# Waiting unit behind the norm, HGRN outputs inside the gate unit, and products of constants in waits of TensorE

**Profile.** The page is one execution under the profiler, slowest core; times in us unless marked ns, Lnnn a source line. Parts: engine busy times, 40 slices in busy tenths (PEclk is TensorE's granted clock), DMA queues, the critical chain, the costliest instruction groups (busy, mean ns, idle before and its releaser), DMA issues.

```text
span 2714.5 us, 41733 instructions
## 1 busy us (share of the span) xinstructions
PE 2625.8 (97%) x16341; PEld 2357.3 (87%) x16341; DVE 1778.2 (66%) x2175; ACT 1390.2 (51%) x1931; POOL 254.2 (9%) x387
## 2 busy tenths in 40 slices
PE   7889999899999999999999899999999999999998
PEld 6879989799988998888889788888988888898887
DVE  6858855565566776666666666666666666677665
ACT  4654446543554655545445554554554454565543
POOL 4221011200100112000001100000010000022000
PEclk8989989899999999999999999999999999999999
DMA  9639944275555544555554355555555555553553
GB/s 367 217 113 362 346 145 133 93 257 186 180 203 195 164 141 137 201 190 190 185 190 159 125 192 193 172 203 195 181 193 186 196 183 187 169 163 126 185 185 124
DMA packets 349405, 509.59 MB, mean 188 GB/s; under 512 B 9413, under 2 KB 302364, under 8 KB 345180
## 3 DMA queue, kind: packets, MB, share of 16 engines
q1 hardware_dynamic: 344080, 494.89, 53.1%
q0 software_dynamic: 4384, 12.00, 1.2%
q10 hardware_dynamic: 812, 0.91, 0.1%
HBM read 505.93 MB, written 1.84 MB: 187 GB/s over the span
## 4 chain that ended last, share of the span: by engine, by line
PE 84%; DVE 7%; ACT 4%; issue 2%; DMA 1%; POOL 1%; DVEq 0%; ACTq 0%
PE B L637 19%; PE B L638 10%; PE Y L600 9%; PE Y L602 9%; PE Y L601 9%; PE B L600 7%; PE B L601 7%; PE B L602 7%; ACT w_hi L1419 2%; DVE M L1977 1%; DVE w_lo L1967 1%; DMA raw<-in_w_in 1%; ACT junk L1430 1%; ACT h_both L1485 1%; PE B L962 1%
## 5 line engine op out<-in xcount | busy, mean ns | idle before, releaser
L1967 DVE TENSOR_TENSOR w_lo<-raw,w_hi 128x2048 fp32r<-128x2048 f32 (+1 forms) x409 | 930.1, 2274 | 248.8 <-ACT w_hi L1419 248.8
L1419 ACT ACTIVATE w_hi<-raw 128x2048 fp32r<-128x2048 f32 (+1 forms) x425 | 804.3, 1895 | 445.0 <-PE B L638 259.0
L637 PE MATMUL B<-h_both,w_hi 128*128 128x512 f32 x2304 | 806.6, 393 | 0.0
L638 PE MATMUL B<-h_both,w_lo 128*128 128x256 f32 x2304 | 647.7, 281 | 0.0
L637 PEld LDWEIGHTS B<-h_both,w_hi 128*128 128x128 f32 x2304 | 432.7, 188 | 95.2
L638 PEld LDWEIGHTS B<-h_both,w_lo 128*128 128x128 f32 x2304 | 433.4, 188 | 2.7
L600 PE MATMUL B<-h_both,w_hi 128*128 128x256 f32 x1356 | 386.3, 285 | 1.0 <-DVE w_lo L1967 0.7
L601 PE MATMUL B<-h_both,w_hi 128*128 128x256 f32 x1356 | 383.3, 283 | 0.0
L602 PE MATMUL B<-h_both,w_lo 128*128 128x256 f32 x1356 | 383.1, 283 | 0.0
L1977 DVE TENSOR_TENSOR xn<-B,xn 128x256 f32<-128x256 f32 (+1 forms) x296 | 114.3, 426 | 345.6 <-ACT xn L1424 337.5
L600 PE MATMUL Y<-w_hi,a_hi 128*128 128x512 f32 x812 | 319.2, 393 | 0.9 <-DVE M L2610 0.5
(11 more groups left out here) (373 smaller groups left out, 3525.6 us busy)
## 6 DMA issues: line engine op xcount, KB each, us to landing
raw<-in_ffn_w_in SPq DMA_DIRECT2D x176, 1024.0 KB, 5.0
raw<-in_ffn_w_out SPq DMA_DIRECT2D x88, 1024.0 KB, 4.8
raw<-in_w_gate_up SPq DMA_DIRECT2D x44, 1024.0 KB, 5.5
M<-in_w_ada SPq DMA_DIRECT2D x37, 1024.0 KB, 8.7
raw<-in_hgrn_w_in SPq DMA_DIRECT2D x32, 1024.0 KB, 5.3
raw<-in_w_down SPq DMA_DIRECT2D x22, 1024.0 KB, 4.9
raw<-in_w_in SPq DMA_DIRECT2D x14, 1024.0 KB, 5.6
raw<-in_diff_w_in SPq DMA_DIRECT2D x12, 1024.0 KB, 5.1
```

The costliest lines, as they stand in the source:

```text
L637: pe.matmul(B[banks[c]], hi[:, s], h_both[:, k, :, :].rearrange("p a b -> p (a b)"), start=k == 0, stop=False)
L638: mm = pe.matmul(B[banks[c]][:, 0:S], lo[:, s], h_hi[:, k, :], start=False, stop=k == KD - 1)
L1419: act.activation(w_hi[st.n % RING][:, 0:n], raw[st.r % RING][:, 0:n], ACT.Copy).then_inc(unit_rounded, 1)
L1967: dve.tensor_tensor(w_lo[s][:, 0:n], raw[st.r % RING][:, 0:n], w_hi[s][:, 0:n].bitcast(F32), ALU.subtract).then_inc(unit_split, st.step("" ...
```

**Timings so far.**

- median of three runs: 2715.43 us (2712.29 to 2716.86)
- profiled execution: 2716.26 us, span 2714.5 us
- mean granted clock of TensorE: 0.984
- PE busy: 2625.8 us (97%)
- PEld busy: 2357.3 us (87%)
- DVE busy: 1778.2 us (66%)
- ACT busy: 1390.2 us (51%)
- POOL busy: 254.2 us (9%)

**Reference program.**

```python
def rmsnorm(x, g): return x * rsqrt(mean(x * x) + 1e-6) * g
# first_block, twice
h = rmsnorm(x, g_mix_pre[l]) * (1.0 + scale_a) + shift_a
x = x + gate_a * rmsnorm(hybrid_mixer(h, ...), g_mix_post[l])
h = rmsnorm(x, g_ffn_pre[l]) * (1.0 + scale_f) + shift_f
x = x + gate_f * rmsnorm(swiglu(h, w_gate_up[l], w_down[l]), g_ffn_post[l])
# second_block, four times; hgrn, diff, pool, hgrn as mixer
h = h + 0.5 * rmsnorm(swiglu(rmsnorm(h, gn[0]), ...), gn[1])
h = h + rmsnorm(mixer(rmsnorm(h, gn[2])), gn[3])
h = h + 0.5 * rmsnorm(swiglu(rmsnorm(h, gn[4]), ...), gn[5])
# inside hgrn: o = (masked k_r^T q_r) v + q_inter S0, S0 = k_state^T v of the first half
```

**Patch.** At a modulated boundary ScalarE no longer rounds the waiting unit between the squares of tile 0, but behind the square of tile 1 of x; VectorE splits it in one piece ahead of the parts of tile 1, where it did so in two halves around the norm. TensorE takes the first half of the up unit's rounded products before it turns tile 1 and the second half after. It also multiplies `ident` by `ones` 5 times before it turns tile 0 and 9 times after it, and 18 times ahead of the unit `uq` of the first mixer; nobody reads these results. In HGRN the outputs of the chunk before run between the two tiles of the unit g, where they stood ahead of it. The sums by columns take all 128 columns of ones where they took one, each result overwriting all but one column of the one before.

```diff
--- before.py
+++ after.py
@@ -695,6 +695,12 @@
                 if last:
                     st.alias(f"{p}.y1", names[1])
 
+            def idle_products(n, bank):
+
+
+                for _ in range(n):
+                    pe.matmul(bank[:, 0:P], ident[:, :], ones[:, :], start=True, stop=True)
+
             def turned_input(p, t, g):
 
                 pe.wait_ge(vector_step, st.at(f"{input_of[p]}.x{t}.{g}"))
@@ -741,12 +747,17 @@
 
 
                 if modulated(p):
+                    idle_products(5, B[0])
                     transposes(p, xn, 0)
+                    idle_products(9, B[0])
                     units = [unit()]
                     works[0][0](units[0], 0, p)
-                    units.append(unit())
-                    works[1][0](units[1], 0, None, "rounded")
+                    units.append(unit(True))
+                    split = st.units(st.r + RING, 0)
+                    works[1][0](units[1], 0, None, "rounded", range(KD // 2))
                     transposes(p, xn, 1)
+                    works[1][0](units[1], 0, None, "rounded", range(KD // 2, KD))
+                    pe.wait_ge(unit_split, split)
                     works[1][0](units[1], 0, None, "rest", range(KD))
                 elif turned:
                     units = [unit(True)]
@@ -897,6 +908,8 @@
                 mm.then_inc(tensor_step, st.step(f"{p}.latT"))
                 stationary_half(B[0], q_f, 1, f"{p}.q_f")
 
+                if l == 0:
+                    idle_products(18, B[7])
                 pe.wait_ge(scalar_step, st.at(f"{p}.v_f.ev"))
                 pe.wait_ge(vector_step, st.at(f"{p}.latT.h"))
                 at("uq")
@@ -1024,7 +1037,7 @@
                         sum_columns(f"{p}.cols1", acc[:, D:2 * D], B[4])
                         if l == 0:
                             pe.wait_ge(vector_step, st.at("M0.acc2"))
-                            sum_columns("M0.cols2", tmp, B[4][:, 8:16])
+                            sum_columns("M0.cols2", tmp, B[4][:, 8:16 + P])
                     elif s == 13:
                         units["out0"] = take("out0")
                         pe.wait_ge(vector_step, st.at(f"{p}.oh.fox"))
@@ -1064,10 +1077,11 @@
                     mm = pe.matmul(B[b], ones[:, :], src[:, c * 512:c * 512 + 512], start=True, stop=True)
                 mm.then_inc(tensor_step, st.step(name))
 
-            def sum_columns(name, src, o, by=ones[:, 0:1], which=None):
+            def sum_columns(name, src, o, by=ones[:, :], which=None):
+
 
                 for k in range(src.shape[1] // P) if which is None else which:
-                    mm = pe.matmul(o[:, k:k + 1], src[:, k * P:k * P + P], by, start=True, stop=True)
+                    mm = pe.matmul(o[:, k:k + P], src[:, k * P:k * P + P], by, start=True, stop=True)
                 mm.then_inc(tensor_step, st.step(name))
 
             def hgrn(p):
@@ -1175,8 +1189,7 @@
                     stationary_unit(1, "q", c)
                     scores(c - 1)
                     moving_unit(2, "v", c, lambda: state_product(c - 1))
-                    outputs(c - 1)
-                    moving_unit(3, "g", c)
+                    moving_unit(3, "g", c, lambda: outputs(c - 1))
                 scores(3)
                 state_product(3)
                 turn(0)
@@ -1352,7 +1365,7 @@
             pe.transpose(B[4][:, 0:8], rows_c[0:8, :], ident_c[0:8, 0:8]).then_inc(tensor_step, st.step("c.T"))
             pe.wait_ge(scalar_step, st.at("c.col"))
             pe.wait_ge(early_loaded[0], 16)
-            sum_columns("M0.direct", early_raw[0], B[3], col[:, C_C + EARLY_DIRECT:C_C + EARLY_DIRECT + 1])
+            sum_columns("M0.direct", early_raw[0], B[3], col[:, C_C + EARLY_DIRECT:C_C + EARLY_DIRECT + 1].to_broadcast([P, P]))
             pe.wait_ge(t5_loaded, st.at("t5.loaded"))
             columns("L0", 43, 2, rows)
             pe.wait_ge(vector_step, st.at("M0.part.1"))
@@ -1444,6 +1457,21 @@
                     to_h(p, 1)
                     act.wait_ge(vector_step, st.at(f"{prev}1.1"))
                     square(f"{p}.sq1", 1, x[:, 1, :])
+                    return
+                if modulated(p):
+                    act.wait_ge(st.sem_of(f"{post}.y0"), st.at(f"{post}.y0"))
+                    square(f"{post}.psq0", 4, Yt[:, 0, :])
+                    act.wait_ge(vector_step, st.at(f"{prev}0"))
+                    square(f"{p}.sq0", 0, x[:, 0, :])
+                    act.wait_ge(st.sem_of(f"{post}.y1"), st.at(f"{post}.y1"))
+                    square(f"{post}.psq1", 5, Yt[:, 1, :])
+                    to_h(p, 0)
+                    act.wait_ge(vector_step, st.at(f"{prev}1"))
+                    square(f"{p}.sq1", 1, x[:, 1, :])
+                    hi(lead)
+                    if p[0] == "F":
+                        hi(lead)
+                    to_h(p, 1)
                     return
                 for t in range(NT):
                     if post:
@@ -2023,12 +2051,11 @@
                     return
                 post_norm(0)
                 if modulated(p):
-                    lo_first(p, lead)
                     pre(p, 0)
                     post_norm(1)
                     to_h(p, 0)
-                    lo_second(lead)
                     pre(p, 1)
+                    lo(lead)
                     to_h(p, 1)
                     return
                 if p:
```

**Predicted.** TensorE, busy 97% of the span, sets the time, so only waits and lower-clock stretches can be won. Boundaries 9, HGRN 8, latents 1 and sums 1 make 19 us, giving 2696; predicted 2697 us, range 2688 to 2708.

**After the run.** Change in run time: -1.0%.

The changed kernel takes 2687.88 us (median of four runs, 2684.16 to 2689.41) against 2715.75 us (four runs of the kernel before): a ratio of 0.9897, interval 0.988 to 0.9915, or 27.9 us less. The profiled execution took 2684.16 us, the fastest of the four, so the traces differ by more than the medians do: 32.1 us of span. The mean granted clock went from 0.984 to 0.994 in the two profiled executions, and it was 0.989 to 0.991 in the other three runs of the changed kernel.

The account below looks back on a forecast made before the run.

Parts of the forecast that it names:

- the HGRN term: HGRN outputs: 2.8 us of gate products run first in TensorE's 11.3 us of waits for the copied state; 8 us gained.
- The shifted boundaries: F0, M1, F1: earlier square of x about 1 us, full clock 2.5 us at each; 10.5 us, counted as 9.
- held back 1.5 us: Shifted boundaries: 9 us counted of 10.5, since the clock may drop once.
- The latents: Wait of 5.76 us, then 4.4 us at 0.50: eighteen products cover about 2 us; 2.1 if the clock holds, counted as 1.
- The wide sums: Sums by columns: one costs a weight load either way, and may warm the clock for the first unit; 1 us.
- The strongest way to the other side: Clock drops anyway, half the up unit waits some 3 us per boundary, HGRN wait returns at scores; near 2722 us; slower 0.03.
- the later second rounding: Shifted boundaries: the second half of the up unit now also waits for a later second rounding, counted as nothing.

**Why the prediction was too small.**

The forecast was 2697 us, from a sum of 19 us less, and the time was 2687.9, 27.9 us less. Half of the gain is the move of the HGRN outputs into the gate unit (14.35 us with it alone), a third the new order and the products of constants at the three shifted boundaries (9.7 us alone). The direction was right. The step that failed is the size of the HGRN term: the forecast had 8 us for it, which makes 6.4 of the 8.9 us by which its sum fell short.

**The HGRN outputs are the main cause of the miss and half of the gain.** The forecast gave the move 8 us: it took the 11.3 us for which TensorE waited for the copied state, took off 3.3 for what would stay or return at the next chunk or the last one, and put the stretch at half clock behind the wait at nothing. With the move alone the kernel took 2700.43 us against 2714.78, 14.35 us off, and each of the two mixers was 7.2 to 7.4 us shorter. The waits for the state fell by 9.0 us, from 11.3 to 2.3 in the full change, and nothing returned: the waits behind (1.9 us before the last scores, 0.6 us before the last transposes) stayed as they were. And the forecast counted only the wait. In each mixer the first wait, of 3.26 us, was followed by about 3.4 us at a granted clock of 0.51, as the timeline and the windows of the kernel before show:

```profile
957.48 0.76 PE L1140 MATMUL Y<-M 128*128 128x128 f32 x2 [3.26 <-DVE M L1974]
...
957.50:961.00 3.50, 3.50 (x16) 3.50 (x17) 3.02 (x3) 1.42 (x2) 3.50 (x4) 0.51 0.05 11
```

Filling that wait with products that nobody reads, without moving anything, made one mixer 1.5 us shorter; in the other the clock fell at a later wait instead, and it became 2.55 us longer. With the outputs moved but the products of constants left out of the full change, the clock fell once in one mixer, behind a later wait of 1.93 us, and that mixer was 5.8 us shorter in place of 7.4. So in both kernels that show it about 3.4 us at the lower clock cost 1.5 to 1.6 us. All of TensorE's waits in the mixer fell by 4.9 us (9.2 to 4.3 by the list of waits), so waits and clock make 6.4 of 7.4 us; the last microsecond is not attributed. The Trainium skill, page TensorE: Matmul & The Clock Gate, section Terms, puts the penalty of the time at the lower clock at half of it; an estimate by that is 1.7 us for these 3.4 us, and the 1.5 us measured agree.

**The shifted boundaries were understood, and sized somewhat low.** The forecast had 1 us at each from squaring x ahead of the rounding of the waiting unit, and 2.5 us from the clock, 10.5 us in all, of which it counted 9. The stretches at the three boundaries shrank by 4.3, 4.1 and 3.7 us, 12.1 in all. With the full change but for the products of constants they shrank by 5.9 us, so the order gives more than 1 us each: 1.9 at F0, 1.6 at F1 and 2.5 at M1, where the stretch at half clock behind the boundary was also shorter. At F0 the first wait fell from 1.95 to 1.02 us, as forecast, and the forecast overlooked a third wait, further on in the first pair of units, where TensorE had turned tile 1 and waited for its parts. In the kernel before:

```profile
193.97 0.39 PE L600 MATMUL B<-w_hi,h_both 128*128 128x256 f32 x1 [0.70 <-DVE h_both L2065]
```

This wait of 0.7 us stands behind all three boundaries in every kernel with the old order and behind none with the new one, where half of the up unit's products come behind the turning of tile 1. With the products alone, in the old order, they shrank by 6.9 us: the clock is then 1.00 behind the boundary, though the work starts when it did. By time of the whole kernel the boundaries alone gave 9.7 us and the products alone 5.8 us.

**The clock held behind waits that were filled in part.** The forecast held back 1.5 us in case it fell once. It stayed at 1.00 at all three boundaries, with 0.62 us left of the second wait, in the profiled execution of the changed kernel and in those of the three others with these products. Without the products the second wait was 2.63 us with nothing in it, and 26 matmuls took 5.6 us at 0.50.

**The latents were sized by a wrong price.** The forecast took 18 products to cover 2 us. They took 4.18 us, 0.23 us each, since each is two matmul instructions in the trace, and the wait left over was 1.22 us. The clock stayed at 1.00. The stage M0 as a whole came 2.5 us earlier in the profiled execution, start and latents together, and up to 1.2 us of that can be scatter; how much is the latents' was not tried by itself.

**The wide sums were named with a vague reason.** The forecast had them warm the clock at the start for 1 us. What the trace shows is inside F0: behind 5.81 us of sums against one column the clock is 0.51 for 6.9 us with PE busy all the time by the profile's count, and with 128 columns it stays 1.00 and the sums take 5.52 us. Put back alone into the changed kernel, the one-column sums brought the stretch at half clock back and 3.1 us with it in that stage, but only 1.5 us in the total, which is within the spread of the runs.

**The strongest way to the other side did not come.** It had the up unit wait some 3 us at each boundary for its later rounding and splitting. The timeline of the changed kernel marks no wait of TensorE in the up unit at any of the three boundaries; at F0 tile 1's transposes stand in its middle at 184.39 us. To count the later second rounding as nothing was right.

Together: 14.35 us from the HGRN move alone and 9.7 us from the boundaries alone make 24.1 of 27.9 us. The other 3.8 us are the sums and the latents, and what the clock does elsewhere; the medians do not divide them further. In the two profiled executions the parts are the mixers with 14.7 us, the boundary stretches with 12.1, the rest of F0 with 3.1 (the wide sums) and M0 with 2.5, 32.4 in all against a span that is 32.1 us shorter. How much of this the other three executions of the changed kernel kept, which took 2687.4 to 2689.4 us, is not known.

**What to carry to other kernels.**

Where TensorE waits a few microseconds, look at the granted clock behind the wait before you price its removal: here a wait of 3.3 us cost about 4.8, though a fall of the clock that is spared in one place can come at a later wait. A wait that can't be shortened can still be filled with products that nobody reads, if they end before the awaited data comes; moving real work into it gives more, as it takes the wait away too. And put the piece that an engine owes the critical chain ahead of the piece that only fills a ring, as with the square of x here.

**What the runs showed of the hardware.**

That the profile counts TensorE as busy does not mean that it keeps its clock. With PE busy 7.10 of 7.10 us, first on full products and then on one-column sums, it fell to 0.51 towards the end of the sums. It did so in the profiled executions of all six kernels with one-column sums there, and in neither of the two with 128-column sums. Widening a plain f32 product from 1 to 128 columns cost no time: 48 records in 5.81 us before, 48 in 5.52 after.

The window of the kernel before that holds those sums:

```profile
336.00:343.10 7.10, 7.10 (x55) 6.69 (x54) 5.00 (x4) 2.43 (x2) 0.00 (x0) 1.00 0.77 283
```

Where the clock falls differs between kernels that are alike in that place: behind the same wait of 1.93 us in mixer 3m it stayed at 1.00 in the kernel before and fell for about 10 us when an earlier wait had been filled; in mixer 0m it fell behind the same wait for about 3.4 us in the changed kernel without its products of constants, and in no other kernel. The mean granted clock of runs of one kernel differs by up to 0.005 (0.989 to 0.994 for the changed kernel), and the slowest and fastest of them by 5.3 us. The Trainium skill, page TensorE: Matmul & The Clock Gate, section What's actually happening, says that the point at which the clock rises varies from run to run, as the window over which the chip watches the activity runs freely and is not reset when a kernel starts. These runs show such a scatter and not its cause. A gain of a microsecond or two is better read from its own stage, in the traces of several kernels, than from the total.
